# State-space stage of a hybrid block: the order of projection, Toeplitz columns and chunk states on TensorE

## The edit

The copy `u_ch` moves from the place of `toep` into that of the states (`flat`, the place of `x_all`). GpSimd clears `toep` at the very start. TensorE's order becomes: quarters 0 and 1 of the projection, the transposes, the Toeplitz columns, quarter 2, states of quarters 0 and 1, quarter 3, states of quarter 2, states of quarter 3. Transposes and columns use four banks of PSUM in turn rather than eight. The transposes now wait for `w1` alone, not for `m_out`. The states of a quarter wait for the loads of that quarter alone (`u_back[q]`). VectorE finishes the columns ahead of the last doubling of the phases, and each quarter of its work on the states waits for three or four stores of `u_ch` (`u_out`), since it writes where `u_ch` lay. SyncE stores and loads the columns between the second and the third quarter of `u_ch`; its queue is worked in order.

```diff
--- before.py
+++ after.py
@@ -123,7 +123,7 @@
         w1 = [scratch[:, i * n_st:(i + 1) * n_st].rearrange("p (j s h) -> p j s h", j=PAIRS, s=STEP) for i in range(2)]
         ph_re, ph_im = (scratch[:, (2 + i) * n_st:(3 + i) * n_st].rearrange("p (j c) -> p j c", j=PAIRS) for i in range(2))
 
-        u_ch = toep[:, :, :].rearrange("p g n -> p (g n)").rearrange("p (b s c) -> p b s c", b=4, s=STEP)
+        u_ch = flat[:, 0:2 * n_st].rearrange("p (b s c) -> p b s c", b=4, s=STEP)
         y_ch = scratch[:, 0:2 * n_st].rearrange("p (b s c) -> p b s c", b=4, s=STEP)
         gel = toep[:, :, :].rearrange("p g n -> p (g n)")
         tmp = sb("tmp", [P, PAIRS * (STEP + 1) * GCH])
@@ -147,7 +147,8 @@
         dve_step, act_step = sem("dve_step"), sem("act_step")
         tr_ready, tr_used = sem("tr_ready"), sem("tr_used")
         c_tr, c_used = sem("c_tr"), sem("c_used")
-        u_ready, u_used, u_out, u_back = sem("u_ready"), sem("u_used"), sem("u_out"), sem("u_back")
+        u_ready, u_used, u_out = sem("u_ready"), sem("u_used"), sem("u_out")
+        u_back = [sem(f"u_back{b}") for b in range(4)]
         w1_ready, m_tr, m_used = sem("w1_ready"), sem("m_tr"), sem("m_used")
         mo_ready, k_ready, k_used, k_diag, k_out, t_back = (sem(n) for n in ("mo_ready", "k_ready", "k_used", "k_diag", "k_out", "t_back"))
         toep_zero = sem("toep_zero")
@@ -186,20 +187,20 @@
                 sp.dma_start(b_glu[:, :], I["b_glu"][0].rearrange("(k p) -> p k", p=P)).then_inc(par_in, 16)
 
             for b in range(4):
+                if b == 2:
+                    sp.wait_ge(k_diag, 1)
+                    sp.dma_start(S["k"].rearrange("g h n -> h g n"), k_sb[:, :, :]).then_inc(k_out, 16)
+                    sp.wait_ge(k_out, 16)
+                    sp.wait_ge(toep_zero, 1)
+                    for s in range(STEP):
+                        sp.dma_start(toep[s * GCH:(s + 1) * GCH, :, s * GCH:],
+                                     S["k"].rearrange("g h n -> h g n")[:, :, 0:P - s * GCH]).then_inc(t_back, 16)
                 sp.wait_ge(u_used, 2 * b + 2)
                 sp.dma_start(S["u"][b * P:(b + 1) * P, :, :], u_ch[:, b]).then_inc(u_out, 16)
                 sp.wait_ge(u_out, 16 * (b + 1))
                 for s in range(STEP):
                     sp.dma_start(u_grp[s * GCH:(s + 1) * GCH, 8 * b:8 * b + 8, :],
-                                 S["u"][b * P:(b + 1) * P, s, :].rearrange("(g h) c -> h g c", h=GCH)).then_inc(u_back, 16)
-
-            sp.wait_ge(k_diag, 1)
-            sp.dma_start(S["k"].rearrange("g h n -> h g n"), k_sb[:, :, :]).then_inc(k_out, 16)
-            sp.wait_ge(k_out, 16)
-            sp.wait_ge(toep_zero, 1)
-            for s in range(STEP):
-                sp.dma_start(toep[s * GCH:(s + 1) * GCH, :, s * GCH:],
-                             S["k"].rearrange("g h n -> h g n")[:, :, 0:P - s * GCH]).then_inc(t_back, 16)
+                                 S["u"][b * P:(b + 1) * P, s, :].rearrange("(g h) c -> h g c", h=GCH)).then_inc(u_back[b], 16)
 
             sp.wait_ge(u_ready, 8)
             sp.dma_start(w_u[:, 0:4, :], I["w_glu"][0].rearrange("(k p) n -> p k n", p=P)).then_inc(glu_w, 16)
@@ -216,11 +217,10 @@
 
         @block.gpsimd
         def _(pool):
+            nc.gpsimd.memset(toep[:, :, :], 0.0).then_inc(toep_zero, 1)
             pool.wait_ge(rstd_done, 2)
             for i in range(TT - 2, TT):
                 nc.gpsimd.tensor_scalar(x_all[:, i, :], x_all[:, i, :], ssq[:, 3, i:i + 1], None, ALU.mult).then_inc(h2_done, 1)
-            pool.wait_ge(u_out, 64)
-            nc.gpsimd.memset(toep[:, :, :], 0.0).then_inc(toep_zero, 1)
 
             for b in range(5):
                 if b < 4:
@@ -252,20 +252,24 @@
                 act.wait_ge(tr_ready, n + 1)
                 nc.scalar.activation(hT[:, k, t * HALF:(t + 1) * HALF], psb[n % 8][:, :], ACT.Copy, scale=gain[:, k:k + 1]).then_inc(tr_used, 1)
 
-            for b in range(4):
+            def turned_u(b):
                 for t in range(2):
                     n = 2 * b + t
                     act.wait_ge(u_ready, n + 1)
                     nc.scalar.copy(u_ch[:, b].rearrange("p s c -> p c s")[:, t * 64:(t + 1) * 64, :],
                                    psb[n % 8][:, :].rearrange("p (c s) -> p c s", s=STEP)).then_inc(u_used, 1)
 
+            turned_u(0)
+            turned_u(1)
             for n in range(8):
                 act.wait_ge(m_tr, n + 1)
-                nc.scalar.copy(m_in[n // 4][:, 4 * (n % 4):4 * (n % 4) + 4, :], psb[n][:, :].rearrange("p (j n) -> p j n", j=4)).then_inc(m_used, 1)
+                nc.scalar.copy(m_in[n // 4][:, 4 * (n % 4):4 * (n % 4) + 4, :], psb[n % 4][:, :].rearrange("p (j n) -> p j n", j=4)).then_inc(m_used, 1)
 
             for q in range(8):
                 act.wait_ge(k_ready, q + 1)
-                nc.scalar.copy(bank_groups(k_sb, q), psb[q][0:GCH, :].rearrange("p (g n) -> p g n", g=4)).then_inc(k_used, 1)
+                nc.scalar.copy(bank_groups(k_sb, q), psb[q % 4][0:GCH, :].rearrange("p (g n) -> p g n", g=4)).then_inc(k_used, 1)
+            turned_u(2)
+            turned_u(3)
 
             for q in range(8):
                 act.wait_ge(y_ready, q + 1)
@@ -438,6 +442,13 @@
             a, b = (sm(PR), sm(PI)), (sm(21), sm(22))
             n = 1
             while n < CHUNKS:
+                if 2 * n == CHUNKS:
+                    dve.wait_ge(par_in, 16 * 3)
+                    dve.wait_ge(k_used, 8)
+                    ks = [GCH, GROUPS, GCH]
+                    t3 = tmp[0:GCH, 0:GROUPS * GCH].rearrange("p (g h) -> p g h", g=GROUPS)
+                    mul(t3, d_sb[:, :].unsqueeze(2).broadcast_to(ks), ident[0:GCH, 0:GCH].unsqueeze(1).broadcast_to(ks))
+                    o.tell(v.tensor_tensor(k_sb[:, :, 0:GCH], k_sb[:, :, 0:GCH], t3, ALU.add), k_diag)
                 new = (ph_re[:, :, n:2 * n], ph_im[:, :, n:2 * n])
                 old = (ph_re[:, :, 0:n], ph_im[:, :, 0:n])
                 sc = [tmp[:, i * 1024:i * 1024 + PAIRS * n].rearrange("p (j c) -> p j c", j=PAIRS) for i in range(2)]
@@ -446,15 +457,9 @@
                 a, b = b, a
                 n *= 2
 
-            dve.wait_ge(par_in, 16 * 3)
-            dve.wait_ge(k_used, 8)
-            shape = [GCH, GROUPS, GCH]
-            t3 = tmp[0:GCH, 0:GROUPS * GCH].rearrange("p (g h) -> p g h", g=GROUPS)
-            mul(t3, d_sb[:, :].unsqueeze(2).broadcast_to(shape), ident[0:GCH, 0:GCH].unsqueeze(1).broadcast_to(shape))
-            o.tell(v.tensor_tensor(k_sb[:, :, 0:GCH], k_sb[:, :, 0:GCH], t3, ALU.add), k_diag)
-
             for q in range(4):
                 dve.wait_ge(s_ready, 2 * q + 2)
+                dve.wait_ge(u_out, 48 if q < 2 else 64)
                 js = slice(4 * q, 4 * q + 4)
                 s_in = [psb[2 * q + i][:, :].rearrange("p (j c) -> p j c", j=4) for i in range(2)]
                 tq = tmp[:, 0:HALF].rearrange("p (j c) -> p j c", j=4)
@@ -535,39 +540,56 @@
 
             pe.wait_ge(w_in_, 16)
             pe.wait_ge(tr_used, 2 * KC)
-            for b in range(4):
+
+            def project(b):
                 for t in range(2):
                     for k in range(KC):
                         last = mm(psb[2 * b + t][:, :], w_u[:, k, b * P:(b + 1) * P], hT[:, k, t * HALF:(t + 1) * HALF], start=k == 0, stop=k == KC - 1)
                     last.then_inc(u_ready, 1)
 
-            pe.wait_ge(u_used, 8)
-            pe.wait_ge(mo_ready, 1)
-            for n in range(8):
-                for q in range(4):
-                    last = nc.tensor.transpose(psb[n][:, q * P:(q + 1) * P], w1[n // 4][:, 4 * (n % 4) + q].rearrange("p s h -> p (s h)"), ident)
-                last.then_inc(m_tr, 1)
-
-            for q in range(8):
-                pe.wait_ge(m_used, q + 1)
-                for gg in range(4):
-                    j, at = 4 * (q // 2) + gg, (q % 2) * STATE
-                    g = 2 * j + q % 2
-                    for i in range(2):
-                        last = mm(psb[q][0:GCH, gg * P:(gg + 1) * P], b_sb[at:at + STATE, 2 + i, j, :],
-                                  m_out[i][at:at + STATE, j, 0:STEP, :].rearrange("p s h -> p (s h)"), start=i == 0, stop=i == 1)
-                last.then_inc(k_ready, 1)
-
-            pe.wait_ge(u_back, 16 * 4 * STEP)
-            for q in range(4):
+            def states(q):
+                pe.wait_ge(u_back[q], 16 * STEP)
                 for i in range(2):
-                    pe.wait_ge(k_used, 2 * q + i + 1)
                     for jj in range(4):
                         j = 4 * q + jj
                         for g in range(2):
                             last = mm(psb[2 * q + i][g * STATE:(g + 1) * STATE, jj * P:(jj + 1) * P],
                                       m_in[i][:, j, g * STATE:(g + 1) * STATE], u_grp[:, 2 * j + g, :], start=True, stop=True)
                     last.then_inc(s_ready, 1)
+
+            project(0)
+            project(1)
+            pe.wait_ge(w1_ready, 1)
```

(30 more changed lines are left out.)

## The computation

```python
h = rmsnorm(r, norm_mix[i])
z = h @ w_in[i]
u_ssm, q, k, v, ... = split_in(z)          # u_ssm: 1024 x 512 = 32 groups x 16 channels

def s5_scan(u, lam_re, lam_im, log_dt, b_re, b_im, c_re, c_im, d_skip):
    lam = lax.complex(lam_re, lam_im)
    dt = jnp.exp(log_dt)[:, None]
    lam_bar = jnp.exp(lam * dt)
    b_bar = ((lam_bar - 1.0) / lam)[..., None] * lax.complex(b_re, b_im)
    c = lax.complex(c_re, c_im)
    bu = jnp.einsum('gph,lgh->lgp', b_bar, u_seq)
    # s_t = lam_bar * s_(t-1) + bu_t, along 1024 positions, 64 complex states per group
    _, states = lax.associative_scan(combine, (a, bu), axis=0)
    y = jnp.einsum('ghp,lgp->lgh', c, states).real
    return y + d_skip * u

y_ssm = jax.nn.gelu(y_ssm)
y_ssm = y_ssm * jax.nn.sigmoid(y_ssm @ w_glu[i] + b_glu[i])
```

## The kernel as it stood

| | us |
|---|---|
| median of 3 runs | 2855.26 |
| lowest, highest | 2854.49, 2856.16 |
| the profiled execution | 2853.3 |
| its span | 2851.3 |
| TensorE busy in the span | 2674.4 (94%) |
| VectorE busy | 1923.9 (67%) |
| ScalarE busy | 1150.3 (40%) |
| GpSimd busy | 475.9 (17%) |

### Profiler output for the unedited kernel

One profiled execution on the slowest core, in us unless ns is written; L12 is line 12 of the kernel. 1 busy time (PEld: TensorE's weight loads), 2 busy tenths in 40 slices (PEclk: granted clock), 3 DMA queues, 4 the chain that ended last, 5 costly groups with the idle time before them and its releaser, 6 DMA issues. The chain is left out here.

```text
span 2851.3 us, 37969 instructions
## 1 busy us (share of the span) xinstructions
PE 2674.4 (94%) x12427; PEld 1735.8 (61%) x12428; DVE 1923.9 (67%) x3267; ACT 1150.3 (40%) x1501; POOL 475.9 (17%) x503
## 2 busy tenths in 40 slices
PE   6798999999999898589999999999999999999968
PEld 3565444444476467256676767666666666776756
DVE  8834699999477645456676766566666666776636
ACT  4112511111234211245565555545555555665522
POOL 0010054110000110412112212112122121221210
PEclk9859999999999899889999999999999999999989
DMA  4432000012100333669799889789798788998832
GB/s 125 71 76 94 30 30 34 25 53 70 56 1 1 128 122 116 180 245 360 250 380 321 311 295 354 270 285 365 281 345 296 278 280 287 369 358 281 309 112 93
DMA packets 271636, 565.57 MB, mean 198 GB/s; under 512 B 43202, under 2 KB 59108, under 8 KB 271556
## 3 DMA queue, kind: packets, MB, share of 16 engines
q1 hardware_dynamic: 244740, 516.75, 50.5%
q0 software_dynamic: 23760, 41.54, 6.2%
q10 hardware_dynamic: 3056, 6.24, 0.9%
HBM read 518.50 MB, written 52.12 MB: 200 GB/s over the span
## 5 line engine op out<-in xcount | busy, mean ns | idle before, releaser
L1528 ACT CAST d_leads<-ring 128x1536 fp32r<-128x1536 f32 x272 | 401.8, 1478 | 307.1 <-PE banks L1881 307.1
L1879 PE MATMUL banks<-d_leads,d_xl 128*128 128x512 f32 x816 | 375.0, 460 | 0.0
L1657 DVE TENSOR_TENSOR d_rests<-ring,d_leads 128x1536 fp32r<-128x1536 f32 x136 | 238.6, 1755 | 173.1 <-ACT d_leads L1528 173.1
L1657 DVE TENSOR_TENSOR rest_y<-ring,d_leads 128x1536 fp32r<-128x1536 f32 x136 | 238.9, 1757 | 140.4 <-ACT d_leads L1528 136.3
L1880 PE MATMUL banks<-d_leads,d_xr 128*128 128x512 f32 x816 | 318.0, 390 | 0.0
L1871 PE MATMUL banks<-ring,d_xf 128*128 128x512 f32 x544 | 263.6, 607 | 3.6 <-issue 3.6
L1528 ACT CAST d_leads<-d_w_d 128x1536 fp32r<-128x1536 f32 x136 | 201.3, 1480 | 101.5 <-PE banks L1881 101.5
L940 PE MATMUL banks<-hT,b_wring 128*128 128x512 f32 x512 | 222.3, 592 | 0.0
L1496 POOL DMA_INDIRECT s_r<-d_y_rows,d_cur x34 | 55.5, 1634 | 984.3 <-ACT d_y_rows L1555 523.8
L1880 PEld LDWEIGHTS banks<-d_leads,d_xr 128*128 128x128 f32 x816 | 153.7, 188 | 61.1 <-issue 32.5
L1879 PEld LDWEIGHTS banks<-d_leads,d_xl 128*128 128x128 f32 x816 | 153.6, 188 | 60.9 <-issue 25.3
(11 more groups left out here) (418 smaller groups left out, 4812.5 us busy)
## 6 DMA issues: line engine op xcount, KB each, us to landing
ring<-w_gate SPq DMA_DIRECT2D x136, 1024.0 KB, 8.3
ring<-w_up SPq DMA_DIRECT2D x136, 1024.0 KB, 10.6
d_w_d<-w_down SPq DMA_DIRECT2D x136, 1024.0 KB, 8.8
b_wring<-w_in SPq DMA_DIRECT2D x7, 2048.0 KB, 8.0
a_x_all<-x SPq DMA_DIRECT2D x8, 512.0 KB, 6.2
s_mix_s<-b_buf SPq DMA_DIRECT2D x16, 256.0 KB, 2.0
s_gate_a<-b_buf SPq DMA_DIRECT2D x16, 256.0 KB, 2.0
c_gate<-s_gate_a SPq DMA_DIRECT2D x16, 256.0 KB, 2.8
```

The source lines that it names most:

```text
L1528: nc.scalar.copy(lead[h % SLOTS], raw(u, t, slice(0, SPLIT))).then_inc(lead_done, 1)
L1657: v.tensor_tensor(rest[h % SLOTS], raw(u, t, slice(0, SPLIT)), lead[h % SLOTS].bitcast(F32), ALU.subtract).then_inc(rest_done, 1)
L1879: mm(to[t], l[:, k, :], lead[h % SLOTS][:, k, :], start=False, stop=False)
```

## On the chip

Run time stayed within half a per cent, down by 0.41%.

| | before | changed |
|---|---|---|
| median | 2854.9 us (6 runs) | 2843.11 us (6 runs) |
| lowest, highest | 2853.74, 2856.16 | 2842.21, 2844.24 |
| ratio, 95% interval | | 0.9959, 0.9948 to 0.997 |
| the profiled execution | 2853.3 us | 2844.24 us |
| ten more runs, later | 2853.85 us (12 runs) | 2842.37 us, 2840.18 to 2855.2 |

The changed kernel is 0.4% faster. The later ten runs show something more: eight took 2840.2 to 2844.2 us and two took 2854.75 and 2855.2 us. So of its 16 runs 14 gained about 10 to 14 us and two gained nothing. All 44 runs of the kernel before lie between 2852.5 and 2856.2 us.

What follows compares the result with a forecast made beforehand. TensorE was taken to set the end: the Toeplitz wait goes, a wait for the input's reloads comes, so half-speed output products start 1.5 us later than 130.04 or up to 3 us earlier; 2856 us, range 2831 to 2861.

Steps and rivals of the forecast that it cites:

- a clock once at half speed stays there through the output products: TensorE after the wait for the last reloads: clock falls as before, so the 192 output products run at half speed, about 60 us.
- VectorE did finish the Toeplitz columns early: VectorE, just before the last doubling: columns finished at 96.2 us, loads landed at 115 us, removing TensorE's wait for them.
- SyncE's order: SyncE's in-order queue: store of quarter 2, ready at 98 us, issued at 109.5, landing behind the Toeplitz loads at about 117.
- the predicted path: TensorE: projection ends about 115 us, idles some 8, works 2, idles 4 to 5; last states end about 131.5.
- The rival of the forecast, a faster kernel: TensorE's clock holds at 1.00 through the broken wait; output products need 30 us, end at 170; about 2833 us, one chance in four.

## Looking back

### Why the prediction was wrong

The prediction was 2856 us, no change, with 2831 to 2861 us as its range; the changed kernel took 2843 us, 0.4% less than the kernel before.

**The step that failed: a clock once at half speed stays there through the output products.** The prediction saw that the wait for the last reloads is long enough for TensorE's clock to fall, and took from the kernel before that it would then stay at 0.50 for all 192 output products, 60 us. In that kernel the products follow the wait directly. In the changed kernel the last 32 state products, 3.7 us, stand between the wait and the output products. In the profiled execution the clock fell at 130 us, the state products ran from 135.6 to 139.2, and from 140 us it was 1.00: the output products took 34.4 us (139.2 to 173.6) instead of 60.0. This is the main cause of the gain. The trace of the kernel before already held a return of the clock, in the gated linear unit: 0.50 at 194 to 198 us, 1.00 at 202 to 206. So that trace showed a low clock coming back under other products, and the prediction looked only at the output products. The cause is shown from several sides:

- When the changed kernel missed this return, its time was that of the kernel before. One such execution was profiled: output products from 131.7 to 191.7 us with the clock at 0.50, and 2855.2 us in all. Two of 16 runs took about that long.
- When only the last quarter of state products was moved, in the kernel before, to the place right ahead of the output products, five of ten runs took 2839 to 2848 us and five 2857 to 2859; the one profiled was of the slower five, and its clock stayed at 0.50. With the last two quarters moved, four of four took 2836 to 2841 us, and in the one profiled the clock returned while they ran. Without the move none of 44 runs was under 2852 us.
- With two banks of output products put ahead of the last state products, the profiled run kept 0.50 through 15 us of output products, with TensorE busy without a break, and rose right behind the state products. Its time was 2847 us; three more of the ten runs were near that, five took 2842 to 2845 us and one 2856, by paths that no profile shows.

The Trainium skill, "TensorE: Matmul & The Clock Gate", section "What's actually happening", says that activity releases the throttle, and "HAM oscillation — how this bites in real kernels" that waits bring it back. The falls in the waits for loads agree, and so does the rise behind the state products. But uninterrupted busy time alone was not enough here: the kernel before ran its output products from 130 to 190 us at 0.50. The measurement decides: in these traces it mattered which products ran after the wait.

**The steps that held.** VectorE did finish the Toeplitz columns early, at 96.7 us (predicted 96.2), and TensorE no longer waited for them. SyncE's order did put the store of quarter 2 behind the Toeplitz loads: issued at 109.7, landed at 116.1 us (predicted 109.5 and 117), and VectorE started its states there. The clock did fall in the wait that this makes. The 2855.2 us execution followed the predicted path at its ends: projection done at 116.6 (115), last states at 131.7 (131.5), output products until 191.7. Between them the waits were shorter than predicted, 4.8 and 2.9 us instead of 8 and 4 to 5, and the state products longer, 3.7 us each at half speed instead of 2; the errors nearly cancelled, which is luck for the end point.

**The rival of the forecast, a faster kernel, had the wrong mechanism.** It let the clock hold through the wait, at one chance in four and 2833 us. It also let all 20 us that it gained in the output products reach the end, while in the changed kernel's first profile the idle time ahead of the gated linear unit grew by 10.4 us. In neither profile of the changed kernel did the clock hold through the wait: in one it fell and returned, in the other it fell and stayed. A path of return was not weighed at all, so the middle of the forecast sat where only two of 16 runs came.

**Why 25.7 us saved in the output products became 6.1 us at the gated linear unit.** They began 9.2 us later than in the kernel before, 1.6 us by the new path and 7.6 us more since in this execution the Toeplitz columns, too, ran mostly at half speed (19.6 us instead of 11.1). The clock fell 1.9 us into them, after waits of 1.2 and 2.4 us; in the 2855.2 us execution, where the second wait was 1.1 us, it held. And the idle time behind the output products grew from 4.4 to 14.8 us: 25.7 - 9.2 - 10.4 = 6.1. The unit itself took 1.2 us less, so that 7.3 of the 9.1 us between the two profiled executions lie here. The longer idle time is put down to SyncE's queue, which the runs show in part. Its first store of the output waits behind the next weights' load, which waits for VectorE's last states at 161.7 us. With that load put behind the stores the first store went out at 140.4 us, and four of ten runs took 2834.7 to 2839.7 us, where none of the changed kernel's 16 was under 2840.2. The idle time in its profile was 4.4 us, but there the output products ended 4.8 us later, so how much of the 10.4 us the queue costs isn't measured. The median, 2841.3 us, lies only 1 to 2 us below the changed kernel's, and two of those ten runs took 2855.2 and 2863.6 us.

**An earlier start alone gives nothing.** With quarter 2 of the projection ahead of the columns these ran at full speed and the output products began 6.2 us earlier, and four of five runs still took 2843.3 to 2843.9 us. In the profiled one the output products caught up with VectorE, waited 1.3 us, and the clock was at 0.50 from about 153 us to their end at 179.7. In the profiled execution of the changed kernel they begin late enough that no such wait is seen.

**What stays open.** Why 3.7 us of state products bring the clock back in one execution and not in the next of the same program, and whether the changed kernel really misses more seldom (two of 16) than the kernel before with one quarter moved (five of ten), isn't shown: the profiles show when the clock moved, not what decided it. That the missing runs of the altered kernels took the same path as the profiled ones is inferred from their times alone. The changed kernel's other parts (columns in the midst of the projection, four banks in turn, the copy in the states' place) weren't measured one by one; but the kernel before with two quarters of state products moved, a change of two lines, took 2837.7 us (four runs) beside 2842.4 us for the changed one on the same chip, so none of them is needed for the gain.

### What to carry to other kernels

After a wait that drops TensorE's clock, look at which products run first: a stage that runs at half speed for 60 us need not have its wait removed, it may be enough to keep back 64 products (5 us here) that bring the clock up and put them right ahead. Read the clock stretch by stretch in more than one execution before a low clock is taken for a constant: one program showed two paths 12 us apart. And when a stage is made faster, follow the in-order queue that serves it, for here 10 us of the gain were lost behind the faster stage, where the first store of its output stood behind another transfer's wait.

### What the runs showed of the hardware

- With the clock at 0.50, TensorE worked through 60 us of products of 128 columns with 128-column weights without a break and it stayed at 0.50, and so it did through 18 us of Toeplitz columns (weights of 16 columns). Stretches of 3.3 to 3.7 us of state products (weights of 64 columns) were followed by 1.00 within 1.1 us in four profiles, and in a fifth the clock was back 2.7 us after a longer stretch began; in two other profiles 3.7 us of them were not followed by it.
- Inside the same output products at 1.00, waits of 1.3 and 1.4 us were followed by a fall to 0.50 that lasted to their end, 27 and 26 us in the two profiles.
- The path of the clock differs between executions of one program: in the changed kernel the Toeplitz columns took 19.6 us in one profile and 11.1 us in the other, with the same instructions.
- The store of 512 KB issued while the Toeplitz loads (rows of 512 bytes and less) were still under way took 6.5 us from issue to landing, where alone it took 2.6.
